# Gating fourteen of the last expert gathers on the landing of the pick three places ahead

**Trace summary.** How to read it: one execution, slowest core, us unless ns; L and a number is a source line. 1 busy time by engine, 2 the same in 40 slices (tenths; PEclk the granted TensorE clock), 3 DMA queues, 4 the chain that set the end, 5 groups by cost and what they waited for, 6 DMA issues and landing times.

```text
span 358.1 us, 3270 instructions; the slowest of 8 cores (354.8 to 358.1 us)
## 1 busy us (share of the span) xinstructions
PE 245.8 (69%) x1148; PEld 95.8 (27%) x1148; DVE 175.5 (49%) x474; ACT 56.5 (16%) x150; POOL 112.9 (32%) x145
## 2 busy tenths in 40 slices
PE   5999589999996676872756652545650846656665
PEld 1445145465751343651100010100100200100011
DVE  1262033225212101899744459954469844544446
ACT  2143000153111001122000030000300100300000
POOL 2059913300000000572534341253331443447100
PEclk9999699999999699998765565595555675655558
DMA  7999999999999999999999999999999999999992
GB/s 185 322 338 356 328 332 331 346 324 344 342 341 339 331 357 344 335 336 326 345 333 339 350 340 340 336 339 345 321 344 338 344 342 344 340 342 330 334 322 107
DMA packets 15177, 117.56 MB, mean 328 GB/s; under 512 B 1845, under 2 KB 2614, under 8 KB 4154
## 3 DMA queue, kind: packets, MB, share of 16 engines
q0 software_dynamic: 9536, 67.11, 55.0%
q1 hardware_dynamic: 5480, 50.22, 41.8%
q10 hardware_dynamic: 146, 0.04, 0.0%
HBM read 117.10 MB, written 0.26 MB: 328 GB/s over the span
## 4 chain that ended last, share of the span: by engine, by line
DMA 56%; PE 26%; DVE 8%; issue 4%; POOL 2%; SPq 2%; ACT 0%; DVEq 0%; POOLq 0%
DMA ring<-in_uv,expert 39%; DMA ring<-in_w 17%; PE bank L235 7%; PE bank L509 5%; PE bank L245 4%; POOL ring L796 2%; PE bank L456 2%; PE bank L365 2%; PE bank L156 1%; PE bank L377 1%; PE bank L303 1%; PE bank L166 1%; DVE ring L1071 1%; SPq L119 1%; SPq L120 1%
## 5 line engine op out<-in xcount | busy, mean ns | idle before, releaser
L509 PE MATMUL bank<-ring,select 128*64 128x512 f32 x252 | 105.2, 954 | 84.8 <-DVE select L1079 84.2
L796 POOL DMA_INDIRECT ring<-in_uv,expert x62 | 68.5, 1106 | 165.9 <-PE bank L509 96.6
L1071 DVE CUSTOM_DVE_ANT_0 ring<-ring,hn 128x1024 f32<-128x1024 f32 x64 | 78.3, 1225 | 67.2 <-DMA ring<-in_uv,expert 67.0
L509 PEld LDWEIGHTS bank<-ring,select 128*64 128x64 f32 x252 | 19.3, 191 | 170.0 <-DVE select L1079 163.8
L683 ACT ACTIVATE gelu<-dot 128x1 f32<-128x1 f32 x64 | 13.0, 203 | 167.6 <-DVE dot L1071 167.6
L235 PE MATMUL bank<-ring,xs 128*64 128x512 f32 x96 | 24.2, 652 | 4.0 <-DMA ring<-in_w 4.0
L1079 DVE TENSOR_SCALAR select<-both_halves,gelu,share 128x64 f32<-128x64 f32 x64 | 20.6, 322 | 1.0 <-ACT gelu L683 0.8
L177 PE MATMUL bank<-ring,xg 128*128 128x512 f32 x32 | 17.2, 674 | 0.2 <-DMA ring<-in_w 0.2
L456 PE MATMUL bank<-ring,hgT 128*64 128x256 f32 x128 | 14.8, 381 | 3.0 <-DMA ring<-in_w 3.0
L245 PE MATMUL bank<-ring,memnT 128*128 128x512 f32 x32 | 14.2, 595 | 1.0 <-DVE memnT L823 1.0
L737 POOL PARTITION_BROADCAST gate_bias<-gate_rows x12 | 6.6, 548 | 18.3 <-issue 13.0
(11 more groups left out here) (215 smaller groups left out, 255.6 us busy)
## 6 DMA issues: line engine op xcount, KB each, us to landing
ring<-in_w SPq DMA_DIRECT2D x20, 2048.0 KB, 33.1
ring<-in_w SPq DMA_DIRECT2D x2, 1024.0 KB, 13.1
ring<-in_w SPq DMA_DIRECT2D x3, 512.0 KB, 8.9
mem<-in_mem SPq DMA_DIRECT2D x1, 1024.0 KB, 17.1
keysT<-in_keysT SPq DMA_DIRECT2D x1, 1024.0 KB, 32.9
ring<-in_uv,expert POOLq DMA_INDIRECT x62, 29.7
xT<-in_xT SPq DMA_DIRECT2D x4, 192.0 KB, 6.8
ring<-in_w SPq DMA_DIRECT2D x2, 256.0 KB, 4.5
```

Of the source, the lines that this page charges most:

```text
L509: last = pe.matmul(bank[7][half * T:(half + 1) * T, :], mem["select"][:, j % NSEL, :], v_row(j)[:, half], start=(j == 0), stop=(j == PICKS ...
L796: pool.indirect_dma_start(out=gather_buffer(mem, j), out_offset=None, in_=io["uv"], in_offset=bass.IndirectOffsetOnAxis(ap=mem["expert"][: ...
L1071: dve.tensor_tensor_reduce(out=u, in0=u, in1=mem["hn"], scale=1.0, scalar=0.0, op0=ALU.mult, op1=ALU.add, accum_out=mem["dot"][:, j:j + 1] ...
```

**Starting point.**

- time, median of 3 runs: 361.95 us (361.89 to 363.07)
- profiled execution: its own time: 359.99 us
- span of its slowest core (core 6): 358.1 us (the cores: 354.8 to 358.1)
- busy in the span: PE 69%, VectorE 49%, GpSimd 32%, ScalarE 16%
- DMA: 117.56 MB, mean 328 GB/s
- of it, gathers (queue q0): 9536 packets, 67.11 MB
- chain that ended last: DMA 56% of the span, PE 26%, DVE 8%
- gathers, time of GpSimd for one issue: 1106 ns mean, 938 ns median

**Reference program.**

```python
s1, i1 = lax.top_k(s[..., 0, :], PEER_TOPK)          # 16 of 128 keys, for each of 8 heads
s2, i2 = lax.top_k(s[..., 1, :], PEER_TOPK)
cand = s1[..., :, None] + s2[..., None, :]
top_s, pos = lax.top_k(cand_flat, PEER_TOPK)          # 16 experts of 16384 for each token and head
eidx = jnp.take_along_axis(cidx, pos, axis=-1)
g = jax.nn.softmax(top_s, axis=-1)
u_sel, v_sel = u[eidx], v[eidx]                       # rows of 1024 floats each
a = jax.nn.gelu(jnp.einsum('btd,bthkd->bthk', hb, u_sel), approximate=False)
return jnp.einsum('bthk,bthkd->btd', g * a, v_sel)
```

**Change tried.** Before GpSimd issues gather j, for j from 46 to 59, it also waits until gather j-3 has raised its `rows_loaded` semaphore to the full count, 16 for each use of the buffer. The wait of VectorE for the same semaphore stays as it was. The picks, their order, their buffers and their bytes are the same.

```diff
 APART = 2
+GATED, AHEAD = range(PICKS - 18, PICKS - 4), 3
...
         elif j == EARLY or j % half == 0:
 
             pool.wait_ge(sem["picked"], j // half + 1)
+        if j in GATED:
+            pool.wait_ge(sem["rows_loaded"][(j - AHEAD) % NUV], 16 * ((j - AHEAD) // NUV + 1))
         if j >= NUV:
             pool.wait_ge(sem["rows_used"], j - NUV + 1)
```

**Estimate beforehand.** DMA was taken to bound the stretch from 330 us on. Of at most 3 us won at the end, 1.4 was counted after renewed drift and gate losses: 361.95 - 1.4 = 360.6 us, range 358.6 to 363.8.

**After the run.** New time over old: 1.0069, so slower.

The changed kernel takes 364.73 us (median of 7 runs, 363.93 to 365.95) against 362.44 us (7 runs, 361.89 to 363.35) for the kernel before on the same chip. The ratio is 1.0069, 95% interval 1.0049 to 1.0088: slower by 0.7%. The two medians lie 2.3 us apart.

What follows compares the result with a forecast made beforehand.

Steps and rivals of the forecast that it cites:

- I expect no bubble there: At the gates, picks 46 to 59: the slowest DMA engine keeps two picks, about 6 us, queued while GpSimd reacts.
- a few tenths of a microsecond: At the gated picks: what the gate may lose, a few tenths of a us set against the gain.
- GpSimd's 0.94 us: At each gated issue: GpSimd spends 0.94 us, covered by about 6 us queued on the slowest DMA engine.
- The engines are some 4 us apart: At the kernel's end: the DMA engines finish some 4 us apart, read from shares of 0.92 and then 0.43.
- In step, pick 61 would land near 345 us: At the kernel's end: with engines in step, dots hide behind transfers and the end is 352 us, at most 3 us gained.
- three dots behind the late pick 61: Near the end: three dots of about 1.7 us follow one another behind the late landing, the last at 352.44.
- I count 1.4 us: Whole kernel: net gain of 1.4 us, after four ungated picks let engines drift and the gate loses a few tenths.
- The rival: Gated picks: nobody gets the idle engines' share, 14 bubbles cost 3 to 4 us, giving 365.5 us; slower had chance 0.23.

**Why the prediction was wrong.**

The prediction was 360.6 us, 1.4 us faster, with a range of 358.6 to 363.8. Measured were 364.73 us, 2.3 us slower than the 362.44 us of the kernel before beside it, and outside the range.

**The main cause.** The first gate opens too late for the DMA engines that are ahead of the slowest one, and the transfers dip for some 20 us behind it. When pick 43 has landed on the slowest engine, a typical engine is a pick further, GpSimd takes 1.8 us for the issue of pick 46, and that pick reaches a typical engine 6.6 us after the issue began (293.46 to 300.06 us on core 6). The transfers fell from 343 and 343 GB/s to 315 and 311 in 290 to 310 us, mean of the cores, which is 0.60 MB or 1.75 us; on core 6 it was 2.6 us. With that one gate alone, and the other thirteen taken away, the dip stayed, and the kernel was 0.42% slower where all fourteen made it 0.64% slower on the same chip. With fourteen gates on the pick four places ahead the loss on that chip was 0.16% (interval -0.03 to 0.36). With the gate on the pick six places ahead, on another chip, there was no dip and no measurable loss (0.11%, interval -0.04 to 0.27). When the first gate was moved to pick 16 or to pick 54, the dip moved with it.

**"I expect no bubble there. Only engines that have run ahead go idle, and if the total of 340 GB/s is what is shared, the late ones get that share."** This is the step that failed. It looked at the slowest engine, which still has two picks queued when the gate opens, and put the cost of the gate at a few tenths of a microsecond. That engine did keep its work, and did get a share: on core 6 its arrivals went from pick 43 to pick 46 in 7.5 us (293.20 to 300.71) in place of 9.0. But it did not take over all that the idle ones left, so the total fell. Then pick 47 was late for every engine, so that by pick 49 the slowest was where it had been before, 311.46 against 311.48 us, while the typical one, 1.0 us later than before at pick 43, was 3.6 us later. The issue was also counted at GpSimd's 0.94 us, and took 1.80 us at 11 or 12 of the fourteen gates. The rate in a gated stretch that is already aligned was foreseen rightly: with 44 gates the transfers ran at 336 to 341 GB/s at 290 to 310 us on core 6.

**"The engines are some 4 us apart."** Right in kind and nearly in size: before the change, on core 6, the last of the 16 arrivals of pick 43 came 4 us behind the typical and 6 us behind the first. The prediction used this for the gain, and did not put it into the cost of the gate. The gate opens when the slowest engine has pick 43, with two picks or 6 us behind it in the queues; what an engine is ahead, it lacks of these 6 us.

**In step, pick 61 would land near 345 us, and the end would be the last piece at about 351, at most 3 us earlier.** Pick 61 did not land earlier: 348.96 us on core 6 before and 349.14 with the change, since the typical engine had it at 348.49 in place of 344.88. That three dots behind the late pick 61 held the end before was read rightly, but they held it by little. The chain that ended last, core 6 before (start us, us, what):

```profile
353.66 0.02 DVE dot L1071
...
353.94 0.32 DVE select L1079
...
354.31 0.68 PE bank L518 x4
```

The last products waited for the selection matrix behind the last dot, and the last piece of pick 63 had landed on the slowest engine at 353.99, only 0.3 us earlier. The 351 us of the prediction are when the typical engine had that piece (350.94). So hiding the dots alone wins 0.3 us, an estimate from these two times, and the rest of the gain is the distance of the slowest engine from the typical one. With the change the end waits for transfers; on core 6 the products of pick 62 did, as the same chain shows:

```profile
343.36 11.37 DMA ring<-in_uv,late
...
354.86 1.09 PE bank L510 x4
```

**"I count 1.4 us" for the gain.** The alignment gave about that: at the last piece the slowest engine was 2.44 us behind the typical one before and 1.10 after, mean of the cores, 1.34 us less. That the sizes agree is partly luck, as 1.4 was the gain left after the costs, taken off an upper bound of 3 without a working. And the typical engine was 2.35 us later by then (1.79 at the gate's start, 0.40 in picks 49 to 61, 0.16 at the end), a term that had been put at a few tenths. The mean core thus loses 1.0 us.

**The rival, engines with rates of their own and a bubble of 0.2 to 0.3 us at each of the 14 gates, 365.5 us,** was near in time for a reason that is not the main one. With 44 gates the loss was 0.50%, where one gate on the same chip had 0.29% and fourteen on three other chips had 0.64 to 0.93%.

**What stays open.** The mean core loses 1.0 us in the one profiled execution of each kernel, and the kernel's time rose by 2.3; how much of the rest is the slowest core's and how much is the difference between executions was not separated. Fourteen gates cost 0.22% more than one on the same chip, with intervals as wide as that; 0.6 us of it shows in the transfers of picks 49 to 61. Leaving picks 56 to 59 free took 0.23% off, also within the intervals, and changed the transfers behind pick 61 by under 0.1 us, so whether the late issue of the split gathers has a part is not settled. Idle engines make up only some 0.6 of the 1.75 us that the mean core's transfers lose. Why the rate stays low behind the gap, at a DMA share of 0.99 and with 8 KB packets that took 418 ns in place of 375, is not explained. The loss was 0.64 to 0.93% on three chips, and why it differs was not tried.

On the time from an issue to its landing behind a reopened gate, the Trainium skill, page "DMA: Bandwidth & Descriptors", section "Anatomy of one DMA", puts a single GpSimd-issued DMA at about 2.0 us plus its bytes at 436 GB/s, which would be an estimate of 4.4 us for 1.05 MB. The trace is above that: the fastest gather of the changed kernel took 7.3 us from issue to landing on core 6, beside others in flight. By the Trainium skill, the same page, section "Why a DMA increments its semaphore by 16 and not by 1", each engine posts its own +1 when its data has landed; the trace agrees, with 16 arrivals for a gather, about 1 to 7 us from the first to the last.

**What to carry to other kernels.**

A wait for "landed on all engines, n picks ahead" must be sized by the engines that are ahead, not by the slowest. When it opens, the slowest engine has n-1 picks queued, and an engine ahead has its lead less than that; this has to cover the time from the issue until data flows. As an estimate from core 6 of the changed kernel: two picks are 6.2 us, the first engine was 4.6 us ahead of the slowest, and the 1.6 us left are less than the 1.8 us of GpSimd's issue alone. With a wait four ahead it would be 4.7 us, with six 10.9. The runs agree: three ahead lost 0.64 to 0.93%, four 0.16%, six nothing measurable. Before counting on a gain from bringing engines into step, read the 16 arrival times of one transfer: the distance of the slowest from the typical at the last transfer bounds what alignment can win, and here aligning cost more than it gave.

**What the runs showed of the hardware.**

- The 16 engines stand apart, and by the same amount, over long stretches: in the kernel before the arrivals of one gather lay 5.0 and 5.1 us apart at picks 42 and 43, and 5.0 at picks 50 to 53, mean of the cores, but 1.7 to 7.4 us at pick 43 on single cores over all profiles in which no gate had been met by then. Once drained they stay together for 15 free picks at least (with one gate, 1.8 us at picks 50 to 53 and 2.2 at 58 to 61). What sets them apart was not tested.
- A shortage of transfers around the first gathers goes with a small spread later: in the first profile of the change, cores 2 and 3 were short of transfers at 140 to 160 us (319 and 278 GB/s), and their engines were 2.4 and 1.7 us apart at pick 43. Over the ten profiles without an earlier gate, each of the seven cores whose spread at picks 42 and 43 was under 3 us had 320 GB/s or less there. The reverse does not hold: one core with 314 GB/s had a spread of 4.9 us.
- Behind the gap the 8 KB packets of the gathers are slower at a full DMA share: 415 to 423 ns in 300 to 310 us in the kernels with the first gate three ahead of pick 46, 375 before and 383 with six ahead, means of the cores.
- GpSimd's issue of a gather mostly took 1.80 us when a landing released it (at 11 or 12 of the fourteen gates) and 0.94 us in the median before. VectorE's dot starts at the same landing and takes 1.22 us, so the two fall together; that one causes the other was not tested.
- The mean DMA share hides a late engine: it was 0.09 in 352 to 354 us of core 6 before, and at 353.99 us the last piece of the last pick landed.
- The kernel before took 360.15, 362.44, 365.04 and 366.09 us in the comparisons on four chips, so a loss of 0.7% can only be read beside runs on the same chip.
